# Where a queue's small loads stand, the factors of the SSD norm, and the order of the last channel tile in a hybrid encoder block

## What was changed

Three things. The four small loads are issued after the last piece of the MLP's second tile (piece 50) and not after piece 42. The norm of y no longer scales y: y is transposed and multiplied as it is, each part of ub (four of its eight row blocks, one feature group) goes to 256 columns of its own in PSUM, and the drain multiplies each with its group's factor and adds them. And the steps around the last channel tile stand in another order: the drain's convolution is a step of its own (`conv`), for the last tile behind `x_turn 6`, and `x_turn 7`, `y_products 3`, `y_turn` and `y_norm` move ahead of products.

```diff
--- before.py
+++ after.py
@@ -84,6 +84,8 @@
         steps.append(("tile", c))
         steps.extend(first)
         steps.append(("drain", c))
+        if tiles[c][0] in ("xs", "xbc"):
+            steps.append(("conv", c))
         steps.extend(after)
@@ -162,12 +164,11 @@
-    put(xs[7], ("silu", 9), first=[("x_turn", 6)])
-    own(uc, 0, ("y_sum", 0), ("y_products", 2))
-    own(uc, 1, ("x_turn", 7))
-    own(ua, 0, ("y_products", 3), ("y_sum", 1))
+    then(("tile", xs[7]), ("drain", xs[7]), ("x_turn", 6), ("conv", xs[7]), ("silu", 9))
+    own(uc, 0, ("y_products", 2), ("y_sum", 0), ("x_turn", 7))
+    own(uc, 1, ("y_products", 3), ("y_sum", 1))
+    own(ua, 0, ("drain", uc), ("y_turn", 0), ("y_norm", 0))
     own(ua, 1)
-    drain(uc, ("y_norm", 0), ("y_turn", 0))
     drain(ua)
@@ -292,7 +293,7 @@
-FINAL_ROWS_AFTER = TILES[tile_of("merge")][2][3]
+FINAL_ROWS_AFTER = TILES[tile_of("ff1", 1)][2][3]
@@ -605,9 +606,9 @@
                 elif kind == "y_norm":
-                    g.wait_ge(y_squares, 1)
-                    own(g.tensor_scalar(stat[:, 18:19], stat[:, 16:17], 1.0 / 512, EPS, ALU.mult, ALU.add))
-                    g.tensor_tensor(stat[:, 18:19], stat[:, 18:19], minus_half[:, :], ALU.pow).then_inc(y_rstd, 1)
+                    g.wait_ge(y_means, 1)
+                    g.tensor_tensor(stat[:, 18:20], stat[:, 18:20], minus_half[:, :].broadcast_to([P, 2]),
+                                    ALU.pow).then_inc(y_rstd, 1)
@@ -863,12 +864,17 @@
                     elif what == "ub":
                         cols = slice(256 * i, 256 * i + 256)
+                        o = ub[:, cols]
+                        v.wait_ge(y_rstd, 1)
                         v.wait_ge(*tile_done(k))
+                        own(v.tensor_scalar(o, BANKS[b][:, 0:256], stat[:, 18:19], None, ALU.mult))
+                        v.scalar_tensor_tensor(out=o, in0=BANKS[b][:, 256:512], scalar=stat[:, 19:20], in1=o, op0=ALU.mult,
+                                               op1=ALU.add).then_inc(bank_read[b], 1)
                         v.wait_ge(*tile_read("gb"))
-                        v.scalar_tensor_tensor(out=ub[:, cols], in0=gates[GATE["gb"]][:, cols], scalar=1.0,
-                                               in1=BANKS[b][:, 0:256], op0=ALU.add, op1=ALU.mult).then_inc(bank_read[b], 1)
                         v.wait_ge(*tile_read("ub", i))
-                        v.tensor_tensor(merged[:, cols], merged[:, cols], ub[:, cols], ALU.add).then_inc(merged_made, 1)
+                        own(v.scalar_tensor_tensor(out=o, in0=gates[GATE["gb"]][:, cols], scalar=1.0, in1=o, op0=ALU.add,
+                                                   op1=ALU.mult))
+                        v.tensor_tensor(merged[:, cols], merged[:, cols], o, ALU.add).then_inc(merged_made, 1)
@@ -885,13 +891,17 @@
                         v.tensor_tensor(tok[ci % 2][:, :], BANKS[b], rrow[:, :], ALU.mult).then_inc(bank_read[b], 1)
-                        v.wait_ge(conv_tap, ci + 1)
-                        conv_rest(ct, xsT[ci % 2][:, :], tok[ci % 2][:, :], 0, T, conv_sum)
...
+                elif kind == "conv":
...
+                    v.wait_ge(conv_tap, ci + 1)
+                    conv_rest(ct, xsT[ci % 2][:, :], tok[ci % 2][:, :], 0, T, conv_sum)
@@ -1028,8 +1038,12 @@
                 elif kind == "y_norm":
-                    v.wait_ge(y_rstd, 1)
-                    v.tensor_scalar(y[:, :], y[:, :], stat[:, 18:19], None, ALU.mult).then_inc(y_normed, 1)
+                    v.wait_ge(y_squares, 1)
+                    for g2 in range(2):
+                        for half in range(2):
+                            i = v.tensor_scalar(stat[64 * half:64 * half + 64, 18 + g2:19 + g2],
+                                                stat[64 * g2:64 * g2 + 64, 26:27], 1.0 / 512, EPS, ALU.mult, ALU.add)
+                    i.then_inc(y_means, 1)
@@ -1105,6 +1119,7 @@
+                first = 256 * part if what == "ub" else 0
@@ -1115,14 +1130,16 @@
-                        begins = part == 0 and kk == 0 and (x == 0 or what == "qq") and (what != "ff2" or i == 0)
-                        ends = n == used[-1] and kk == PIECES[n][2] - 1 and (what != "ff2" or i == 3)
+                        begins = ((part == 0 or what == "ub") and kk == 0 and (x == 0 or what == "qq")
+                                  and (what != "ff2" or i == 0))
+                        ends = (n == (mine if what == "ub" else used)[-1] and kk == PIECES[n][2] - 1
+                                and (what != "ff2" or i == 3))
...
-                            m = pe.matmul(dst[OWN * h:OWN * h + OWN, 0:cols.stop - cols.start], tokens(k), w,
+                            m = pe.matmul(dst[OWN * h:OWN * h + OWN, first:first + cols.stop - cols.start], tokens(k), w,
                                           start=begins, stop=ends)
@@ -1352,7 +1369,7 @@
                 elif kind == "y_turn":
-                    pe.wait_ge(y_normed, 1)
+                    pe.wait_ge(y_made, 2)
```

More of the change, by code:

```diff
@@ L447, in build @@
             sem(n) for n in ("conv_tap", "conv_sum", "conv_silu", "xs_turned", "xw_made", "cb_product", "cb_ready"))
-        y_product, y_made, y_squares, y_rstd, y_normed, y_turned, y_scaled = (
-            sem("y_" + n) for n in ("product", "made", "squares", "rstd", "normed", "turned", "scaled"))
+        y_product, y_made, y_squares, y_means, y_rstd, y_turned, y_scaled = (
+            sem("y_" + n) for n in ("product", "made", "squares", "means", "rstd", "turned", "scaled"))
         merged_made = sem("merged_made")
@@ L757, in _ @@
                     a.wait_ge(y_made, 2)
-                    a.activation(y_sq[:, :], y[:, :], ACT.Square, accum_out=stat[:, 16:17]).then_inc(y_squares, 1)
+                    a.activation(y_sq[:, :], y[:, :], ACT.Square, accum_out=stat[:, 26:27]).then_inc(y_squares, 1)
                 elif kind == "m_turn":
@@ L894, in _ @@
                         v.tensor_scalar(fr[i % 2][:, :], BANKS[b], 0.0, None, ALU.max).then_inc(bank_read[b], 1)
+                elif kind == "conv":
+                    what, i, _ = TILES[k]
+                    ct = i if what == "xs" else 8 + i
+                    ci = CONV_ORDER.index(ct)
+                    v.wait_ge(conv_tap, ci + 1)
+                    conv_rest(ct, xsT[ci % 2][:, :], tok[ci % 2][:, :], 0, T, conv_sum)
                 elif kind == "c_turn":
```

## What the kernel has to compute

```python
def ssd_mixer(z, xbc, dt_raw, conv_w, conv_b, dt_bias, a_log, d_skip, norm_w):
    xbc = jax.nn.silu(causal_depthwise_conv(xbc, conv_w, conv_b))
    ...
    y = ssd_chunked_scan(xs, dt, a, bm, cm) + d_skip[:, None] * xs
    y = y.reshape(b, l, SSD_INNER) * jax.nn.silu(z)
    yg = y.reshape(b, l, SSD_GROUPS, SSD_INNER // SSD_GROUPS)        # 2 groups of 512 features
    yg = yg * lax.rsqrt(jnp.mean(yg * yg, axis=-1, keepdims=True) + EPS)
    return yg.reshape(b, l, SSD_INNER) * norm_w

def reference(...):
    h = rms_norm(x, norm_mix_w)
    qa, ka, va, z, xbc, dt_raw, qs, ks_, vs, gate_logits = split_cols(h @ w_in)
    oa = swa_sink_attention(qa, ka, va, swa_sinks, rel_bias)
    ob = ssd_mixer(z, xbc, dt_raw, conv_w, conv_b, dt_bias, a_log, d_skip, ssd_norm_w)
    oc = stick_breaking_attention(qs, ks_, vs)
    gates = jax.nn.sigmoid(gate_logits).reshape(b, l, 3, D_MODEL)
    ua, ub, uc = oa @ wo[:512], ob @ wo[512:1536], oc @ wo[1536:]
    x = x + (gates[:, :, 0] * ua + gates[:, :, 1] * ub + gates[:, :, 2] * uc) @ w_merge
    h = rms_norm(x, norm_ffn_w)
    x = x + jnp.square(jax.nn.relu(h @ w_ff1)) @ w_ff2
    return rms_norm(x, final_norm_w)
```

## The kernel as it stood

| | us |
|---|---|
| median of 3 runs (lowest, highest) | 316.32 (315.7, 316.9) |
| the profiled execution | 316.31 |
| its span, slowest core (core 1) | 314.6 |
| spans of the 8 cores | 310.7 to 314.6 |
| PE busy, DVE, ACT, POOL | 281.4, 122.1, 83.8, 18.6 |
| transfers | 82.25 MB, mean 261 GB/s |

### One profiled run, no edit

How to read it: one execution, slowest core, us unless ns; L and a number is a source line. 1 busy time by engine, 2 the same in 40 slices (tenths; PEclk the granted TensorE clock), 3 DMA queues, 4 the chain that set the end, 5 groups by cost and what they waited for, 6 DMA issues and landing times.

```text
span 314.6 us, 3562 instructions; the slowest of 8 cores (310.7 to 314.6 us)
## 1 busy us (share of the span) xinstructions
PE 281.4 (89%) x1439; PEld 164.0 (52%) x1439; DVE 122.1 (39%) x218; ACT 83.8 (27%) x119; POOL 18.6 (6%) x48
## 2 busy tenths in 40 slices
PE   0599999999999999999999999699999899878682
PEld 0478744766577675586788883365332233222110
DVE  1796262245545724368677647511101000000002
ACT  2463540163756446331414211000000100000001
POOL 1001283000101100000000000000000000000000
PEclk9999999999999999999999999988888888868887
DMA  6999919998999479999992400299999999999971
GB/s 132 318 362 326 336 48 282 306 326 308 289 282 259 154 226 265 300 329 346 339 328 86 133 0 2 67 316 344 335 348 344 346 334 350 354 334 324 309 234 33
DMA packets 13104, 82.25 MB, mean 261 GB/s; under 512 B 1528, under 2 KB 2336, under 8 KB 3744
## 3 DMA queue, kind: packets, MB, share of 16 engines
q1 hardware_dynamic: 13008, 81.89, 80.7%
q10 hardware_dynamic: 80, 0.13, 0.1%
HBM read 81.75 MB, written 0.27 MB: 261 GB/s over the span
## 4 chain that ended last, share of the span: by engine, by line
PE 54%; issue 35%; DVE 3%; DMA 3%; ACT 2%; POOL 1%; SPq 0%; POOLq 0%; ACTq 0%
PE pj L1137 25%; PE pj L1125 11%; PE pj L1202 6%; DMA raw<-weights 3%; PE pj L1150 2%; PE mx L1337 1%; PE mx L1270 1%; PE mx L1278 1%; PE mx L1346 1%; PE mx L1283 1%; DVE xsT L794 1%; PE mx L1296 1%; PE mx L1222 1%; PE mx L1328 1%; POOL stat L596 1%
## 5 line engine op out<-in xcount | busy, mean ns | idle before, releaser
L1137 PE MATMUL pj<-hH,w_hi 128*128 128x512 f32 x112 | 45.2, 404 | 0.0
L1137 PE MATMUL pj<-hH,w_lo 128*128 128x512 f32 x112 | 43.8, 391 | 0.0
L1137 PE MATMUL pj<-hL,w_hi 128*128 128x512 f32 x112 | 43.7, 390 | 0.0
L1125 PE MATMUL mx<-raw,fT 128*64 128x512 f32 x128 | 36.3, 706 | 5.7 <-DMA raw<-weights 4.2
L1125 PE MATMUL pj<-raw,h2T 128*64 128x512 f32 x128 | 36.3, 725 | 3.2 <-DMA raw<-weights 2.6
L1125 PE MATMUL pj<-raw,hown 128*64 128x512 f32 x160 | 36.5, 598 | 0.0
L815 DVE TENSOR_TENSOR w_lo<-raw,w_hi 128x1024 fp32r<-128x1024 f32 x22 | 26.3, 1233 | 11.2 <-ACT w_hi L657 11.2
L794 DVE SCALAR_TENSOR_TENSOR xsT<-tok,cols,xsT 128x509 f32<-128x509 f32 (+2 forms) x30 | 22.5, 750 | 10.2 <-ACT xsT L643 9.5
L1137 PEld LDWEIGHTS pj<-hH,w_hi 128*128 128x128 f32 x112 | 21.0, 188 | 7.6 <-issue 3.6
L1125 PEld LDWEIGHTS pj<-raw,h2T 128*64 128x64 f32 x128 | 10.7, 159 | 26.9 <-issue 24.6
L1125 PEld LDWEIGHTS mx<-raw,fT 128*64 128x64 f32 x128 | 9.6, 154 | 28.7 <-issue 20.6
(11 more groups left out here) (250 smaller groups left out, 310.2 us busy)
## 6 DMA issues: line engine op xcount, KB each, us to landing
raw<-weights SPq DMA_DIRECT2D x73, 1024.0 KB, 18.4
xin<-x_window SPq DMA_DIRECT2D x4, 512.0 KB, 10.8
raw<-weights SPq DMA_DIRECT2D x4, 512.0 KB, 10.2
trev<-rel_rows SPq DMA_DIRECT2D x2, 128.0 KB, 13.0
x_own<-x_own SPq DMA_DIRECT2D x2, 128.0 KB, 3.2
wrow<-final_norm_w SPq DMA_DIRECT2D x2, 128.0 KB, 4.7
wdt<-w_dt SPq DMA_DIRECT2D x1, 128.0 KB, 18.6
out<-yout SPq DMA_DIRECT2D x1, 128.0 KB, 2.4
```

Of the source, the lines that this page charges most:

```text
L1125: m = pe.matmul(dst[OWN * h:OWN * h + OWN, 0:cols.stop - cols.start], tokens(k), w, start=begins, stop=ends)
L1137: m = pe.matmul(dst, w[:, kk, cols], h[:, kk, :], start=kk == 0 and x == 0, stop=kk == KT - 1 and x == 2)
```

## A guess before measuring

It took the final MLP as paced by its weights, started late behind the queue's 23.0 us wait at x_own. With PE ending at 292.5 on core 1: 316.31 - (307.95 - 292.5) = 300.9 us, range 297 to 307.

## Measured

Faster: a run takes 5.3% less time than it did.

The change takes 299.62 us (median of 4 runs, 298.92 to 300.14), the kernel before 316.07 in the same comparison (4 runs, 315.7 to 316.9). The ratio is 0.9474, with a 95% interval of 0.9446 to 0.9503: about 16.5 us less. The profiled execution took 300.14 us; its span, on core 3, is 298.4, and the eight spans lie between 294.2 and 298.4. All cores have a mean granted clock of 0.991 to 0.998.

What follows compares the result with a forecast made beforehand.

Steps and rivals of the forecast that it cites:

- The bound before, and the loads' side: MLP weights, held up behind x_own, pace the end; restarted earlier, they land by 288.5 us, last matmuls done at 290.8.
- rival (b): MLP: no core held down, the loads bind; 299.9 us, 292 with the best price of a piece; chance 0.15.
- The 3.205 us of a piece: MLP weight stream: each piece after the first costs 3.205 us, with 3.25 and 2.96 as the alternatives.
- x_own: Small load behind pieces 44 to 50: lands at about 211.5 us, costs nothing while a cover of 5 us holds.
- Rival (d): x_own arrives late, at 229 us, and holds the merge drain 12 us: 313 us; chance 0.04.
- Part 2: Last channel tile's chain reordered: a hole of about 1 us before the transposes, ub at 201.2 us, 2.1 us earlier.
- Part 3: Norm factors on the products: 0.6 us of small DVE operations, 0.85 of extra drains under cover; costed at nothing.
- The clock behind ub: After 203.3 us: with no hole there, no dip to a clock of 0.50; 1.1 us come back.
- PE's side of the end: MLP on core 1 at clock 0.80: PE could end at 292.2 us, 292.5 with waits, and sets the time.
- Rival (a): MLP: denser matmuls bring core 3's clock down to core 1's 0.81; 301.7 us; chance 0.20.

Runs made afterwards that it cites:

- e9: The change with most MLP pieces behind piece 50 loading only one half, third chip: 294.13 to 295.06 us in five executions, 309.02 in a sixth.
- e10: The change with the four small loads behind piece 54, third chip: 301.4, 307.75, 321.96 and 324.41 us in four executions.
- e3: The change with y scaled before its transposes, as in the kernel before: 300.49 us, ratio 0.9475.
- e4: The change with the steps around the last channel tile in the old order: 300.76 us, ratio 0.9489.
- e2: The change with the four small loads put back behind piece 42: 315.34 us, ratio 0.9958.
- part 1 alone: The kernel before with only the four small loads moved behind piece 50: 300.47 us, ratio 0.9482.

## Afterwards

### Why the prediction held, and where it didn't

- **The bound before, and the loads' side.** Held. On core 1 the last tile begins 0.4 us earlier than in the execution of before (182.36 against 182.75). The last eight matmuls begin at 287.28 against the 288.5 worked out. In rival (b) the lower bound is 292.6 by the prediction's own terms (283.5 + 0.8 + 6.65 + 1.7) and not 292. The 3.205 us of a piece were a little dear: at 335 GB/s from 217.7 on, one is 3.13. Core 3's PE ends at 291.83 against 291.6, but by a way that was not in the sum, since 1.7 us of it are the clock of 0.50 at the very end.
- **x_own.** Predicted to land at 211.5 and to be needed near 217. Its loads leave core 1 at 196.63 and 197.87 and take 15.7 to 16.0 us: 212.5 and 213.8. The drain comes at 215.21. A cover of 5 us was 1.4 to 2.7, and on core 7 it is used up: there the drain at 215.72 has x_own as its releaser, after the same 4.21 us. Rival (d) had the price 12 us for a late x_own, and with piece 54 the delay of 11.5 did come; only 2.2 of 14.0 us reached the end.
- **Part 2.** Held: the hole before `x_turn 7` 1.15 (about 1), ub at 200.74 (201.2, or 200.8 with the 0.4).
- **Part 3.** The four operations on 64x1 take 0.62 (0.6), ub's four drains 1.82 us and not 0.84: 1.0 more (0.85). The term that failed is their cover. I took it from a trace at 0.81 and said 0.3 us at full clock for the second half; it was 0.45, and 0.47 for the first (0.2 at most). Together 0.9 us, about what part 3 had won.
- **The clock behind ub.** No dip, as predicted. I left core 1 at 0.81 up to the MLP, and it was at 1.00. The MLP began at 217.75 and not at 219.6. The prediction read the dip from core 1 alone; cores 3 and 7 of the kernel before had the same two holes and kept 1.00, so its 1.1 us were not every core's to win.
- **PE's side of the end.** This is the step that failed. The sum took core 1's 0.80 over the whole MLP, PE ending at 292.2, and called core 1 the one that sets the time. It had 1.00 in all of it, as all eight cores had but for core 3's last slices. Rival (b), which I gave 0.15, is what happened: the loads bind everywhere, 299.9 worked out and 299.62 measured. The total came out near because the two sides had been put within 1 us of each other (292.5 and 291.6 on core 3), not because the case was recognised: that closeness is luck. The evidence was there: core 3 did the same work at 0.98 and waited for pieces, and I read core 1's clock as a property of the core and not of the execution. A kernel at full clock has its PE side some 11 us below the loads' (e9, e10).
- **Rival (a), more cores at 0.81.** It does occur, in e3 and e4, and costs about 1 us at most: the times stay at 300.5 and 300.8, and in e4 the longest held core is 1.3 us behind the longest at full clock. Its price of 301.7 assumed a hold over the whole MLP; where it came it began near 250.

The Trainium skill, "TensorE: Matmul & The Clock Gate", in "The HAM clock gate", says that the peak-current limit takes a whole die to 13/16 once three of its cores run dense matmuls. The runs here agree with the level (0.81) and not with the reach: with half pieces cores 4 and 5 had 0.81 while 6 and 7 of their die stayed at full clock, all four with PE busy 32 us or more of the 34 from 246 on, and in the profiled execution of the change no core was held. Here the measurement decides.

**What stays open.** Why the cores of a pair end up to 5 us apart in the change (293.6 and 298.9 for cores 4 and 5 on the third chip) while one of them gets twice the other's rate at 186 to 192 us. Why a hold begins between 204 and 212 in the kernel before and in e2, and between 242 and 251 in e3, e4 and e9, and why the two holes bring the clock down on some cores and not on others; no experiment aimed at it. And why the half pieces move slower with busier engines at 186 to 192 us and not later: H rests on three kernels and wasn't taken apart further. The Trainium skill, "DMA: Bandwidth & Descriptors", in "Bandwidth", advises transfers of 1 MiB and more; the 0.5 MB loads at 136 GB/s against 209 go its way, those at 322 GB/s in the kernel with half pieces don't.

### What to carry to other kernels

In an in-order queue a small load that waits for a late event holds everything behind it: look for the longest wait of the queue, ask which of the loads behind it could already go, and move the small one behind them as far as its reader's own time allows (here 16 us from issue to landing, not 3). Once a stream of weights sets the end, a faster chain ahead of it (3 us earlier here than with part 1 alone) changed nothing that shows, and a slower clock beside it about 1 us at most; measure the distance between the two sides by delaying one, as with x_own, or by thinning the other, as with the half pieces. And don't build a sum on one core's clock in one execution: price the end at each level seen, and give both cases their chance.

### What the runs showed of the hardware

- **0.81 comes in pairs.** Outside the second chip, the held cores of the profiled executions were always (0,1), (2,3), (4,5) or (6,7), one pair or two: one pair in the kernel before, in e2, e3 and e9, two in e4. It goes by the execution, not by the kernel: in the change's first four there was none, on the third chip, by the mean clocks of 0.958 to 0.964, there was one pair in one of them (300.19 us) and two in another (300.74), with none at 299.71 and 300.63.
- **The fall to 0.50 follows holes in PE's work, but not on every core.** After the two holes of 1.79 and 0.83 us it came on four of eight cores in part 1 alone (0.54 from 204 to 206 on core 1) and on six of eight in the kernel before. After the one of 0.83 us it came on none in e3 and e4. It came during 11.5 us of idle in e10, with the transfers full, and after the last waits for weights on core 3 of the change, where it cost 1.7 us; the seven other cores waited up to 1.9 us for single pieces and kept 1.00 up to their last matmul.
- **Chips differ.** The kernel before took 318.72 to 323.1 us on the second chip and 315.25 to 317.85 on the others; on the second all its cores had mean clocks of 0.93 to 0.98.
- **A load's latency is that of its queue.** x_own took 3.2 us from issue to landing in an empty queue, and 16.3 behind the pieces that were still in flight (core 3 of the change).
